# A second staging buffer for half of the expert weights, experts in pairs, and the first low splits moved ahead of a phase boundary, in a fused mLSTM/GLA + hierarchical MoE layer

## What was changed

- `stage_a` (four slices) and `stage_b` (two) are a second staging buffer for slices 0 to 5; experts of odd number use it, those of even number `w_stage`. Slices 6 to 11 keep one buffer. The loops run over pairs of experts.
- Slices 0 to 3 of expert 1 are loaded into `stage_a` during routing, slices 4 and 5 at the start of the expert phase without a wait.
- The sum that completes the slot table, and with it the first gather, comes before the block counts' scan. When GpSimd has started that gather, VectorE makes the low parts of the first four slices of expert 0, still in the routing phase. In the expert phase it counts these pieces as done, splits the other two gate pieces, then the tokens, then the other two up pieces.
- In the expert phase's end, the tiles of the residual that go into staging slices 0 to 5 are loaded once expert 30 is split, the others after expert 31; before, twelve tiles waited for the last expert.
- Several small tiles share memory with others: the square of the residual goes to `xt`, the one-hot tables to `yT_hi` and `yT_lo`, `pick` to `f_norm`.

```diff
+NA, NX = 4, 6
...
-        sq = sb("sq_c", [P, D])
...
-        lane_hot = [sb(f"lane_hot{i}", [P, P], F32R) for i in range(2)]
-        blk_hot = [sb(f"blk_hot{i}", [P, NBC], F32R) for i in range(2)]
+        lane_hot = [yT_hi[0][:, i, :] for i in range(2)]
+        blk_hot = [half[0][:, 4:8, :].rearrange("p c l -> p (c l)") for half in (yT_hi, yT_lo)]
...
                 pool.indirect_dma_start(xg[:, :], None, S["xt"], bass.IndirectOffsetOnAxis(ap=R["slots"][:, 0:1], axis=0)
                                         ).then_inc(xg_sem, 16)
+                pool.memset(begun[:, :], 0.0).then_inc(gather_begun, 1)
...
-                        load_expert_slice(sp, w_gu, w_down, slice(0, 1), i, w_stage).then_inc(w_next, 16)
+                        load_expert_slice(sp, w_gu, w_down, slice(0, 1), i, w_stage[:, i, :]).then_inc(w_next, 16)
+                for i in range(NA):
+                    load_expert_slice(sp, w_gu, w_down, slice(1, 2), i, stage_a[:, i, :]).then_inc(w_next, 16)
                 sp.wait_ge(scattered, 32 * (NT - NTAIL))
                 sp.dma_start(tab[:, :], S["slots"].rearrange("(p c) o -> p (c o)", p=P)).then_inc(tab_in, 16)
-                sp.wait_ge(w_next, 16 * (KC + DE // P))
+                sp.wait_ge(w_next, 16 * (NPC + NA))
...
+                dve.wait_ge(tab_in, 16)
+                dve.wait_ge(tabled, NTAIL)
+                dve.tensor_tensor(R["slots"][:, :], ps_c[:, :], tab[:, :], ALU.add).then_inc(slots_ready, 1)
                 dve.tensor_copy(R["nb"][:, :], nbf[:, :])
                 dve.tensor_tensor_scan(incl[:, :], K["ones"][:, 0:NE], nbf[:, :], 0.0, ALU.mult, ALU.add)
                 dve.drain()
@@ -1760,12 +1768,13 @@
                 dve.drain()
                 dve.tensor_copy(R["first"][:, :], firstf[:, :])
                 dve.tensor_tensor(R["shift"][:, :], firstf[:, :], e16[:, :], ALU.subtract)
-                dve.wait_ge(tab_in, 16)
-                dve.wait_ge(tabled, NTAIL)
-                dve.tensor_tensor(R["slots"][:, :], ps_c[:, :], tab[:, :], ALU.add).then_inc(slots_ready, 1)
-
-
-def experts(nc, sem, K, w_gu, w_down, w_stage, w_hi, w_lo, xg, xg_sem, S, R, norm_final, h1, h1_in, nf):
+                dve.wait_ge(gather_begun, 1)
+                for k in range(KC // 2):
+                    dve.wait_ge(w_hid, KC + k + 1)
+                    dve.tensor_tensor(w_lo[:, k, :], w_stage[:, k, :], w_hi[:, k, :].bitcast(F32), ALU.subtract)
...
-        pick = sb("ex_pick", [P, NT * 2, NE])
+        pick = nf[:, :].rearrange("p (c e) -> p c e", e=NE)
...
+        def staged(par, k):
+
+            if par == 0 or k.start >= NX:
+                return w_stage[:, k, :]
+            return stage_a[:, k, :] if k.start < NA else stage_b[:, k.start - NA:k.stop - NA, :]
+
+        def split_count(i):
+
+            return (UP + i // 2 if i < KC else DP + i - KC) + 1
...
+        def over_pairs(eng, top, block_step):
+
+            def expert(x):
+                first, n = top(x)
+                block_step(x, eng.snap(first), True)
+                with eng.If(eng.snap(n) > 1):
+                    with eng.Fori(1, n) as j:
+                        block_step(x, eng.snap(first + j), False)
+
+            expert((0, None, 0))
+            with eng.Fori(0, NE // 2 - 1) as i:
+                expert((eng.snap(2 * i + 1), i, 1))
+                expert((eng.snap(2 * i + 2), i, 0))
+            with eng.Fori(NE // 2 - 1, NE // 2) as i:
+                expert((eng.snap(2 * i + 1), i, 1))
...
-                with sp.Fori(1, NE) as e:
-                    row = bass.ds(sp.snap(e), 1)
-                    for i in range(NPC):
-                        last = UP + i // 2 if i < KC else DP + i - KC
-                        sp.wait_ge(w_split, NP * e + (last + 1 - NP))
-                        load_expert_slice(sp, w_gu, w_down, row, i, w_stage).then_inc(w_in_sem[i], 16)
+                def load(e, par, slices):
+
+                    row = slice(e, e + 1) if isinstance(e, int) else bass.ds(e, 1)
+                    for i in slices:
+                        if isinstance(e, int):
+                            if i >= NX:
+                                sp.wait_ge(w_split, split_count(i))
+                        else:
+                            sp.wait_ge(w_split, NP * e + split_count(i) - NP * (2 if i < NX else 1))
+                        load_expert_slice(sp, w_gu, w_down, row, i, staged(par, slice(i, i + 1)).rearrange(
+                            "p k n -> p (k n)")).then_inc(w_in_sem[par][i], 16)
+
+                load(1, 1, range(NA, NPC))
+                with sp.Fori(0, NE // 2 - 1) as i:
+                    load(sp.snap(2 * i + 2), 0, range(NPC))
+                    load(sp.snap(2 * i + 3), 1, range(NPC))
 
                 sp.dma_start(nf[:, :], norm_final.rearrange("(o d) -> o d", o=1).to_broadcast((P, D))).then_inc(ahead, 16)
-                for t in range(NPC, NT):
+                for t in (*range(NX), *range(NPC, NT), *range(NX, NPC)):
+                    e = NE - 2 if t < NX else NE - 1
+                    sp.wait_ge(w_split, NP * e + split_count(t if t < NPC else t - NPC))
                     sp.dma_start(h1[t], S["h1"][t]).then_inc(h1_in[t], 16)
-                for i in range(NPC):
-                    last = UP + i // 2 if i < KC else DP + i - KC
-                    sp.wait_ge(w_split, NP * (NE - 1) + last + 1)
-                    sp.dma_start(h1[i], S["h1"][i]).then_inc(h1_in[i], 16)
                 sp.wait_ge(ahead, 16)
 
             @block.gpsimd
             def _(pool):
                 pool.memset(none[:, :], 0).then_inc(y_out, 16)
+                for i in range(NA):
+                    pool.memset(loaded[:, i:i + 1], 0.0).then_inc(w_in_sem[1][i], 16)
...
+                def w_high(x, i):
+                    e, pair, par = x
                     k, c = PIECES[i]
-                    if not isinstance(e, int):
+                    if pair is not None:
                         for s in range(k.start, k.stop):
-                            act.wait_ge(w_in_sem[s], 16 * e)
-                    act.activation(split_of(w_hi, wd_hi, i), w_stage[:, k, c], ACT.Copy).then_inc(w_hid, 1)
-
-                def top(e):
-
-                    if isinstance(e, int):
-                        act.activation(started[:, 0:1], K["one"][:, :], ACT.Copy).then_inc(w_hid, DP)
+                            act.wait_ge(w_in_sem[par][s], 16 * pair + 16)
+                    act.activation(split_of(w_hi, wd_hi, i), staged(par, k)[:, :, c], ACT.Copy).then_inc(w_hid, 1)
...
-                def w_low(e, i):
+                def w_low(x, i):
+                    e, pair, par = x
                     k, c = PIECES[i]
-                    dve.wait_ge(w_hid, NP * e + i + 1)
-                    dve.tensor_tensor(split_of(w_lo, wd_lo, i), w_stage[:, k, c], split_of(w_hi, wd_hi, i).bitcast(F32),
+                    if not (pair is None and i < DP):
+                        dve.wait_ge(w_hid, NP * e + (i + 1 - DP))
+                    dve.tensor_tensor(split_of(w_lo, wd_lo, i), staged(par, k)[:, :, c], split_of(w_hi, wd_hi, i).bitcast(F32),
                                       ALU.subtract).then_inc(w_split, 1)
 
-                def top(e):
-                    for i in range(UP):
-                        w_low(e, i)
-                    if isinstance(e, int):
+                def low_done_before(c, n):
+
+                    dve.memset(started[:, c:c + 1], 1.0).then_inc(w_split, n)
+
+                def top(x):
+                    e, pair = x[0:2]
+                    if pair is None:
+                        half = KC // 2
+                        gate_done = sum(k.stop <= half for k, c in PIECES[:UP])
+                        up_done = sum(k.stop <= half for k, c in PIECES[UP:DP])
+                        low_done_before(0, gate_done)
+                        for i in range(gate_done, UP):
+                            w_low(x, i)
                         x_low(0)
+                        low_done_before(1, up_done)
+                        for i in range(UP + up_done, DP):
+                            w_low(x, i)
+                        rows_and_weights()
+                    else:
+                        for i in range(UP):
+                            w_low(x, i)
                     found = counts(dve, e)
-                    for i in range(UP, DP + 1):
-                        if isinstance(e, int) and i == DP:
-                            rows_and_weights()
-                        w_low(e, i)
+                    for i in range(DP if pair is None else UP, DP + 1):
+                        w_low(x, i)
                     return found
...
+        stage_b = ctx.enter_context(nc.sbuf_tensor("w_stage_b", [P, NX - NA, D], F32))
+        h1 = [w_stage[:, t, :] if t < NPC else stage_a[:, t - NPC, :] for t in range(NT)]
```

(106 more changed lines are left out.)

## What the kernel has to compute

```python
def hier_moe(xn, w_group, b_group, w_expert, b_expert, w_gu, w_down):   # 2048 tokens, D = 1024
    ...
    g_sel = jnp.argmax(g_logit, axis=-1)              # one of 4 groups
    top_v, top_i = lax.top_k(e_logit, TOP_K)          # 2 of 8 experts in it; 32 experts in all
    ...
    def expert_block(args):
        tok, wb, e = args
        xb = xt_pad[tok]
        gate, up = jnp.split(xb @ w_gu[e], 2, axis=-1)     # w_gu[e]: 1024 x 1024
        yb = (jax.nn.silu(gate) * up) @ w_down[e]          # w_down[e]: 512 x 1024
        return yb.astype(f32) * wb[:, None]
    ...
    return y.astype(xn.dtype).reshape(Bsz, S, D)

# around it
h = h + parallel_mixer(rmsnorm(h, norm_mix), ...)
h = h + hier_moe(rmsnorm(h, norm_ffn), ...)
return rmsnorm(h, norm_final)
```

## Where the time went without the edit

| | |
|---|---|
| median of 3 runs | 2090.73 us (2087.65 to 2092.66) |
| the profiled execution, its span | 2086.58 us, 2084.9 us |
| TensorE busy over the span | 1906.2 us, 91% |
| VectorE, ScalarE busy over the span | 1276.6 us (61%), 1017.6 us (49%) |
| first matmul of the expert phase's gate, last matmul of the phase (start) | 1155.08, 2002.15 us |
| one low split of a 128 x 1024 slice on VectorE, mean | 1217 ns |
| ScalarE's idle time before its high splits that a weight load ended | 46.9 us |
| weight loads, 512 KB each, issue to landing, median | 8.5 us (gate and up), 11.3 us (down) |

### One profiled run, no edit

The page is one execution under the profiler, slowest core; times in us unless marked ns, Lnnn a source line. Parts: engine busy times, 40 slices in busy tenths (PEclk is TensorE's granted clock), DMA queues, the critical chain, the costliest instruction groups (busy, mean ns, idle before and its releaser), DMA issues. The chain is left out here.

```text
span 2084.9 us, 33513 instructions
## 1 busy us (share of the span) xinstructions
PE 1906.2 (91%) x10378; PEld 1613.8 (77%) x10379; DVE 1276.6 (61%) x2480; ACT 1017.6 (49%) x1919; POOL 220.7 (11%) x235
## 2 busy tenths in 40 slices
PE   7999999998999799699996899999999999999940
PEld 5888888766888699588885787888888888888830
DVE  4410223477786488766766888666466866674658
ACT  4521333476543477611112577555355756564544
POOL 0000000000000011112322110110001100110034
PEclk9999999999999899899997899999999999999975
DMA  5331212143431499856764799767657985795699
GB/s 172 122 102 66 81 52 67 51 133 103 118 91 56 155 361 353 315 191 228 265 227 150 272 357 373 287 258 276 240 201 275 373 338 204 284 376 213 235 369 372
DMA packets 200544, 456.69 MB, mean 219 GB/s; under 512 B 30672, under 2 KB 88864, under 8 KB 200480
## 3 DMA queue, kind: packets, MB, share of 16 engines
q1 hardware_dynamic: 172656, 357.83, 48.7%
q0 software_dynamic: 16736, 57.69, 7.6%
q10 hardware_dynamic: 11088, 40.38, 4.8%
HBM read 341.57 MB, written 114.26 MB: 219 GB/s over the span
## 5 line engine op out<-in xcount | busy, mean ns | idle before, releaser
L2033 DVE TENSOR_TENSOR w_lo<-w_stage,w_hi 128x1024 fp32r<-128x1024 f32 (+1 forms) x288 | 298.6, 1099 | 33.8 <-ACT w_hi L1966 21.6
L1966 ACT ACTIVATE w_hi<-w_stage 128x1024 fp32r<-128x1024 f32 (+1 forms) x279 | 245.0, 965 | 46.9 <-DMA w_stage<-in_w_gu_dram 46.9
L68 PE MATMUL pe_u<-w_hi,xe_hi 128*128 128x256 f32 x720 | 204.8, 284 | 2.9 <-DVE w_lo L2033 2.6
L69 PE MATMUL pe_u<-w_lo,xe_hi 128*128 128x256 f32 x720 | 201.7, 280 | 0.0
L70 PE MATMUL pe_u<-w_hi,xe_lo 128*128 128x256 f32 x720 | 201.7, 280 | 0.0
L2056 DVE TENSOR_TENSOR hh<-sg,pe_u 128x256 f32<-128x256 f32 x90 | 37.9, 421 | 223.1 <-PE pe_u L70 168.8
L68 PE MATMUL pp<-xT_hi,wp_hi 128*128 128x512 f32 (+1 forms) x416 | 164.7, 396 | 4.0 <-DVE wp_lo L704 3.5
L2033 DVE TENSOR_TENSOR wd_lo<-w_stage,wd_hi 128x1024 fp32r<-128x1024 f32 x128 | 154.7, 1217 | 14.6 <-ACT wd_hi L1966 14.4
L70 PE MATMUL pp<-xT_hi,wp_lo 128*128 128x512 f32 (+1 forms) x416 | 163.5, 393 | 0.0
L69 PE MATMUL pp<-xT_lo,wp_hi 128*128 128x512 f32 (+1 forms) x416 | 163.4, 393 | 0.0
L68 PE MATMUL pe_g<-w_hi,xe_hi 128*128 128x512 f32 x360 | 144.7, 402 | 11.3 <-DVE w_lo L2033 5.7
(11 more groups left out here) (315 smaller groups left out, 4211.7 us busy)
## 6 DMA issues: line engine op xcount, KB each, us to landing
w_stage<-in_w_gu_dram SPq DMA_DIRECT2D x256, 512.0 KB, 8.5
w_stage<-in_w_down_dram SPq DMA_DIRECT2D x128, 512.0 KB, 11.3
s_ys<-ysb ACTq DMA_DIRECT2D x45, 512.0 KB, 8.0
s_ys<-zero_y POOLq DMA_DIRECT2D x32, 512.0 KB
wp_stage<-in_w_in_dram SPq DMA_DIRECT2D x56, 256.0 KB, 3.6
r_kr<-s_kR SPq DMA_DIRECT2D x16, 640.0 KB, 7.6
r_val<-s_val SPq DMA_DIRECT2D x16, 514.0 KB, 8.2
p_early<-in_x_dram SPq DMA_DIRECT2D x16, 512.0 KB, 3.7
```

Source lines behind the costliest of these rows:

```text
L68: pe.matmul(out, ah, bh, start=first, stop=False)
L69: pe.matmul(out, ah, bl, start=False, stop=False)
L1966: act.activation(split_of(w_hi, wd_hi, i), w_stage[:, k, c], ACT.Copy).then_inc(w_hid, 1)
L2033: dve.tensor_tensor(split_of(w_lo, wd_lo, i), w_stage[:, k, c], split_of(w_hi, wd_hi, i).bitcast(F32), ALU.subtract).then_inc(w_split, 1)
```

## Forecast, written ahead of the run

The prediction took TensorE to bound almost all of the expert stage, except behind late weight slices. Its terms, 9 + 0 + 2 = 11 us, took 2090.7 to 2079.7 us; it predicted 2080 us, between 2072 and 2089.

## Timing with the edit

Change in run time: -1.1%.

| | before | after |
|---|---|---|
| median | 2089.29 us (4 runs) | 2066.70 us (4 runs) |
| ratio | | 0.9893, 95% interval 0.9878 to 0.9907 |
| first gate matmul of the experts | 1155.08 | 1151.90 |
| copy of the last block's output (start) | 2002.67 | 1981.87 |
| from that copy to the end of the span | 82.2 us | 82.6 us |

The change took 22.6 us (1.1%) off the median, twice what was forecast. The two profiled executions differ by 20.4 us (spans of 2084.9 and 2064.5 us), as the one before was faster than its median. The traces place these 20.4 us: 3.2 ahead of the first gate matmul, 17.6 between it and the last block's output, nothing behind it (0.4 us lost in this execution).

A forecast was written before the change was run, and what follows sets the result against it.

The forecast's parts named there:

- what late slices cost: Expert phase, stretches with one block per expert: 7.2 and 3.9 us lost behind late weight slices, 11.1 us in all.
- 0 us at the end of routing: Routing's end: boundary 2 to 4 us later, matmuls sooner behind it; net between 1 us gained and 1 lost, taken as 0.
- 2 us at the end: Kernel's end: six of twelve residual tiles load one expert earlier, thinning traffic around last store and first combine gathers; 2 us.
- What bounds the expert phase: Expert stage: TensorE bounds almost all of it, falling short behind late weight slices where experts have one block each.
- The discount from 11 to 9 us: Expert phase: same bytes, same splits and VectorE near its limit, so about 9 of the 11 us come back.
- push the phase boundary back by 2 to 4 us: Routing's end: four early low splits, about 4.9 us, end near 1146.7 and move the boundary from 1147.41 by 2 to 4 us.
- matmuls would then start 4.7 us behind the boundary: Start of the expert phase: two full pieces instead of five, so matmuls start 4.7 instead of 7.7 us after the boundary.
- The 9, 0 and 2 us of the sum: Terms for the expert phase, routing's end and the kernel's end; together 11 us, 2090.7 to 2079.7.
- The fallback on the slow side: Short stretches limited by DMA traffic, VectorE and ScalarE, boundary 4 us longer, doubled loops cost; about 2096 us, slower given 0.05.

## Review

### Why the prediction missed its range

The forecast was 2080 us, between 2072 and 2089, as 2090.7 less 11 us; it measured 2066.7 us, 22.6 us less than before. The main cause of the gain is the second staging buffer. With it, and the early loads that fill it, taken out of the changed kernel the time was 2081.0 us and nine blocks took 19.1 to 20.7 us instead of 18.4; three versions with a second buffer took 2066.3 to 2067.7 us on the same chip, and every block 18.4. The step of the prediction that failed most is the size of what late slices cost: it put 11.1 us, expected 9 of them back, and the traces show 17, all of them back. Two smaller terms were wrong as well: 0 us at the end of routing, where it was 3, and 2 us at the end, where it was nothing.

1. **What bounds the expert phase, and that the second buffer would help: right.** The prediction said that TensorE sets the pace except where experts have one block each, and that it falls short there behind late slices. Per block the trace shows exactly that: nine of the blocks were long, and with the buffer none is.

2. **The size of that loss, 11.1 us: wrong, and it is the largest error.** It was 17 us (11.2 in the six blocks of the first stretch, 5.8 in the three of the second). The forecast counted matmuls in windows of 100 us and took two of them for the whole. The first stretch ran on to 1327, and about 3 us of its loss lay behind the edge at 1300. The full rate, too, was read from a third window as 584 matmuls in 100 us; six blocks without a wait give 650 in 110.31 us, or 589 in 100, which is about another 1.6 us. Nor is the count of a window a fine measure: a 100 us window cuts a block anywhere, and the up matmuls (256 columns) start 0.12 us apart, the others (512 columns) 0.23 us. In the changed kernel, where no matmul waits for a low part, windows of 100 us between 1200 and 1900 hold 577 to 605 matmuls, a spread worth 4.8 us. A window that cuts a stretch prices only what is inside it; the block starts, or the waits of all weight loads (18.9 us over the phase in the kernel before, one line of the profile), had no such edge.

3. **The discount from 11 to 9 us, because VectorE was "near its limit": wrong.** VectorE was 82 to 84% busy and ran at 99.00 us in 110.31 (90%) after the change without holding a matmul. The second buffer got all of it back. The busy share of the DMA engines misled in the same way: 0.97 at 363 GB/s before, 1.01 at 401 GB/s after, for the same 44 MB. The Trainium skill says in Perfetto Trace Analysis, section "Identifying the Most-Contended Engine", that for DMA HBM utilization is to be used instead of occupancy, since 16 engines make occupancy misleading. The trace agrees on the occupancy; the rate alone was no better guide here, as 363 GB/s looked like a limit and was none. What was short was not the rate but the time between a slice's release and its next use: 9.3 us in a long block, with 8.5 to 11.3 us to land, against 16.5 us for a doubled slice. On one chip the six blocks took 116.84 us with no slice doubled, at 377 GB/s, and 110.31 us with only two of twelve doubled, as with six. A DMA limit of 377 GB/s with the buffer as a mere store of bytes would have left 3.7 of these 6.5 us.

4. **No net gain at routing's end: wrong by 3 us.** The forecast let the four early low splits push the phase boundary back by 2 to 4 us, from 1147.41 to 1149.4 or later, though it had them end near 1146.7. They ended at 1146.13 and the boundary was over 0.96 us later, at 1147.09. That matmuls would then start 4.7 us behind the boundary was right (4.8). The boundary lay 4.9 us behind the end of GpSimd's gather issue in the kernel before (1142.48 to 1147.41), with TensorE, VectorE and ScalarE long done, and most of the splits fitted into that time; with them back in the expert phase it came only 0.9 us sooner after the gather's issue. Of the 3.18 us by which the first gate matmul moved, 0.39 us were there already at the first of the last ranking matmuls (1133.60 and 1133.21), which is scatter between executions (that matmul starts anywhere from 1132.57 to 1137.29 in traces of versions of the changed kernel), 0.74 come from the earlier slot sum (gather issued 7.87 and 7.13 us after that matmul), 1.56 from VectorE no longer waiting for ScalarE's first instruction (what is left with the splits put back; this wait was not put back alone), and 0.49 from the early splits. The third was in the diff and in the rows, and the sum left it out: VectorE's first split started 1.53 us after the boundary, released by ScalarE, which was loading its function table (1.28 us). The Trainium skill's ScalarE: Activation LUTs, section "What ACT_TABLE_LOAD costs", states about 1283 ns for the load; the trace agrees.

5. **2 us at the end, from residual tiles loaded earlier: wrong, it was nothing.** No row stood behind the size of this term. From the last output's copy to the end it took 82.2 us before and 82.6 after. The DMA engines were full (share 1.03) in both when the last block was stored, with tiles asked for from 1961.1 to 1978.4 still on their way when the store was issued at 1983.07; the next phase began 7.7 us after the store's issue before and 8.1 us after. Six tiles earlier only changed which traffic stood there. The early tiles were not taken out alone, but the version without any doubled slice has none of them, and its end took 81.6 us; the versions that have them took 81.7 to 82.6.

The 9, 0 and 2 us of the sum measured about 17, 3 and 0, together about the 20.4 us between the two profiled executions; the other 2 us of the medians' 22.6 are spread between executions. The fallback on the slow side (short stretches limited by traffic and splits, doubled loop bodies costing tenths of a us per expert) did not show: all blocks take 18.33 to 18.43 us with the doubled bodies.

The gain was not the same twice: 22.6 us in the first measurement, 16.7 us in a later one. The changed kernel is at 2066 to 2067 us in both, and the kernel before differs. That its slices came later in the one than in the other is likely but not shown, as only the first has a trace of it. A version without a doubled slice lost 6.5 us in the six blocks of the first stretch, where the kernel before, in the first measurement, lost 11.2. Whether the chip or the occasion makes the difference no run tells.

### What to carry to other kernels

Price a loss by the unit of the loop, not by round windows: the start of one recurring instruction in each iteration shows which iterations are long and by how much, and all of them are counted. Where a staging buffer is refilled only after its last reader, compare the time from release to next use with the time to landing; if they are close, doubling the few slices that are used first can be enough (two of twelve here), even where the DMA engines look busy all the time. Before work ahead of a phase boundary is priced, look which engine the boundary waits for: work of another engine that ends before it is nearly free, and a wait on another engine's first instruction behind it is not.

### What the runs showed of the hardware

- A DMA busy share of 0.97 to 1.00 stood beside 363 to 377 GB/s over more than 100 us, and the same bytes went at 401 GB/s at a share of 1.01 when loads were issued earlier. The share did not tell how much more could be moved.
- After GpSimd's indirect gather was issued (1.01 us), the phase boundary was over 4.9 us after the end of the issue, with VectorE done 1.9 us before that end; with the splits on VectorE it was over 0.96 us after VectorE's last instruction. So the boundary itself needs no more than 1 us, and by elimination it is GpSimd that comes to it late after such a gather. The gather's data landed 4.3 us after its issue, so the boundary may have waited for the transfer or for GpSimd itself; no run separates them.
- ScalarE's first instruction after the boundary stood behind a table load of 1.28 us, so that VectorE, which waited for it, began 1.53 us after the boundary; without the wait it began 0.05 us after it.
- In three measurements the kernel with slices on the edge of late took 2082.8, 2083.8 and 2089.3 us, a spread of 6.5; the one with slack took 2066.1 and 2066.7 in two of them.
